# One block for the first group's routing and the second group's recurrent input; the late blocks' first norm moved into the routing

## The edit

Programs of a stage are collected in a `Part`, and `run` puts one or more of them into one block. The first group's routing and the second group's stage 1 share a block. The opening stage norms blocks 0 and 1 alone; the rows of blocks 2 to 4 are loaded after the first weights, and are squared, scaled (on ScalarE), transposed and evicted (on ScalarE) inside the routing, with transposes after the queries of heads 6 and 7 and after the last scores. The gates of the first group's routing keep their differences until the end of the routing; one exponential on all of them follows, and sums, reciprocals and products are done once in the second group's stage 5. The row fetches wait for the end of the routing and for the late transposes by semaphores, and count rows as planned rather than as used.

```diff
-        def block_():
-            return nc.Block(no_gpsimd_drain=True)
+        def run(*parts):
+            with nc.Block(no_gpsimd_drain=True) as block:
...
+                @block.tensor
+                def _(pe):
+                    for p in parts:
+                        if "tensor" in p.programs:
+                            p.programs["tensor"](pe)
...
+        def fetch_for(g_, columns):
+            planned[0] += columns
+            if columns:
+                fetch_rows(g_, planned[0] + RING)
...
# opening stage
-            0, [0, 1, 2, 3, 4], lambda tb: xs[:rows(tb), tb, :], xnT_part, 0, junk)
+            0, [0, 1], lambda tb: xs[:rows(tb), tb, :], xnT_part, 0, junk)
...
                 for a in range(2):
                     load_w(sp_, a, w_in[:, :, COL_L + HC * a:COL_L + HC * (a + 1)])
+                for tb in range(2, 5):
+                    sp_.dma_start(xs[:rows(tb), tb, :], xp[tb] if tb < TB else xsm).then_inc(s_x[tb], 16)
...
# stage 1 (g = 1: second group)
                 def _(pe):
+                    if g:
+                        pe.wait_ge(s_ev_x, 4 * nb)
                     for n in range(LB):
...
+                    if g:
+                        pe.wait_ge(s_l1, PH)
                     for c in range(8):
...
+                    if g:
+                        act.wait_ge(s_rel, 1)
+                        act.activation(gate0, gate0, ACT.Exp).then_inc(s_gexp, 1)
...
                     if columns:
-                        fetch_rows(g_, used[0] + sum(columns) + RING)
+                        g_.wait_ge(s_routed, 1)
+                        g_.wait_ge(s_tr, 4 * (4 + NBG[1]))
+                        fetch_for(g_, sum(columns))
...
# stage 5, second group, VectorE
+                        v.wait_ge(s_gexp, 1)
+                        gates, sums = gate0.rearrange("p (h k) -> p h k", k=16), stats[:, 16:32]
+                        steps_v.did(v.tensor_reduce(sums, gates, AX.X, ALU.add))
+                        steps_v.settle()
+                        steps_v.did(v.reciprocal(sums, sums))
...
# stage 8, TensorE
+                    def turn_late(i):
+                        tb = late[i]
+                        pe.wait_ge(s_xs, before + i + 1)
+                        for q in range(4):
+                            n = 4 * i + q
+                            if n >= 2:
+                                pe.wait_ge(s_ev_x, n - 1)
+                            for j in range(4):
+                                d = 4 * q + j
+                                ins = pe.transpose(PS[:, 5 + 2 * (n % 2), j * P:j * P + rows(tb)],
+                                                   xs[:rows(tb), tb, d * P:(d + 1) * P], ident[:rows(tb), :rows(tb)])
+                            ins.then_inc(s_tr, 1)
+
                     for c in range(PH + 1):
                         if c < PH:
                             queries(c)
-                        if c:
+                        if c == PH:
+                            scores(c - 1)
+                        if c >= 6:
+                            turn_late(c - 6)
+                        if 0 < c < PH:
                             scores(c - 1)
...
# stage 8, ScalarE
+                    def take_late(i):
+                        tb = late[i]
+                        for q in range(4):
+                            n = 4 * i + q
+                            act.wait_ge(s_tr, 4 * before + n + 1)
+                            for j in range(4):
+                                d = 4 * q + j
+                                ins = act.activation(xnT_part(tb, d), PS[:, 5 + 2 * (n % 2), j * P:j * P + rows(tb)],
+                                                     ACT.Copy, scale=gT[:, d:d + 1])
+                            ins.then_inc(s_ev_x, 1)
...
-                        if c:
-                            act.wait_ge(s_rel, c)
-                            act.activation(gexp, rel, ACT.Exp).then_inc(s_gexp, 1)
+                        if c == 0:
+                            square(0)
+                        if c == 1:
+                            square(1)
+                            square(2)
+                        if c == 4:
+                            act.wait_ge(s_ms, 3)
+                            act.activation(rstd[:, 2:5], rstd[:, 2:5], ACT.Sqrt).then_inc(s_root, 1)
+                        if c == 5:
+                            act.wait_ge(s_rx, 1)
+                            for tb in late:
+                                act.activation(xs[:rows(tb), tb, :], xs[:rows(tb), tb, :], ACT.Copy,
+                                               scale=rstd[:rows(tb), tb:tb + 1]).then_inc(s_xs, 1)
+                        if c >= 6:
+                            take_late(c - 6)
...
# stage 8, VectorE, each head
-                        v.wait_ge(s_gexp, head + 1)
-                        did(v.tensor_reduce(gsum, gexp, AX.X, ALU.add))
-                        settle()
-                        did(v.reciprocal(gsum, gsum))
-                        settle()
-                        did(v.tensor_tensor(gate0.rearrange("p (b m) -> p b m", b=2)[:, :, cols],
-                                            gexp[:, 0:2], gsum[:, 0:2].unsqueeze(2).broadcast_to([P, 2, 16]), ALU.mult))
...
-            stage7(g, 8 if g else 0)
-            if g == 0:
-                stage8()
-        stage9()
+        run(stage7(0, 0))
+        run(stage8(), stage1(1, [6] + [8] * 8))
+        run(stage2(1, 4))
...
```

More of the change, by code:

```diff
@@ L85, in settle, with __init__, __enter__, __exit__ @@
         self.eng.wait_ge(self.sem, self.n)
+class Part:
+    def __init__(self):
+        self.programs = {}
+    def __enter__(self):
+        return self
+    def __exit__(self, *_):
+        return None
+    def sync(self, f):
+        self.programs["sync"] = f
+    def gpsimd(self, f):
+        self.programs["gpsimd"] = f
+    def tensor(self, f):
+        self.programs["tensor"] = f
+    def scalar(self, f):
+        self.programs["scalar"] = f
+    def vector(self, f):
+        self.programs["vector"] = f
 TBS = [[0, 1], [2, 3, 4]]
@@ L162, in rows, with _ @@
             return P if tb < TB else NS
-        def block_():
-            return nc.Block(no_gpsimd_drain=True)
+        def run(*parts):
+            with nc.Block(no_gpsimd_drain=True) as block:
+                @block.sync
+                def _(sp_):
+                    for p in parts:
+                        if "sync" in p.programs:
+                            p.programs["sync"](sp_)
+                @block.gpsimd
+                def _(g_):
+                    for p in parts:
+                        if "gpsimd" in p.programs:
+                            p.programs["gpsimd"](g_)
+                @block.tensor
+                def _(pe):
+                    for p in parts:
+                        if "tensor" in p.programs:
+                            p.programs["tensor"](pe)
+                @block.scalar
+                def _(act):
+                    for p in parts:
+                        if "scalar" in p.programs:
+                            p.programs["scalar"](act)
+                @block.vector
+                def _(v):
+                    for p in parts:
+                        if "vector" in p.programs:
+                            p.programs["vector"](v)
         steps_v = Steps(nc.vector, sem("vector_steps"))
@@ L204, in build_trunk @@
         s_route = sem("late_heads_routed")
-        fetched, used = [0], [0]
+        fetched, used, planned = [0], [0], [0]
         SLOT = [c % RING if c < RING_END else (c - RING_END) % RING2 for c in range(N_COLS)]
@@ L294, in transposed_norm @@
         def transposed_norm(k, tbs, src, dst, gcol, junk2):
-            before = (0, 5, 7)[k]
+            before = (0, 2, 4, 7)[k]
+            first = (0, 2, None, 4)[k]
             nb, lo = len(tbs), tbs[0]
@@ L346, in turn @@
                     if i:
-                        pe.wait_ge((s_ev_a, s_ev_v)[q % 2], 2 * (before + i - 1) + q // 2 + 1)
+                        pe.wait_ge((s_ev_a, s_ev_v)[q % 2], 2 * (first + i - 1) + q // 2 + 1)
                     for j in range(4):
@@ L360, in build_trunk @@
         squares, evac_scalar, scale, scale_block, evac_vector, turn = transposed_norm(
-            0, [0, 1, 2, 3, 4], lambda tb: xs[:rows(tb), tb, :], xnT_part, 0, junk)
-        with block_() as block:
+            0, [0, 1], lambda tb: xs[:rows(tb), tb, :], xnT_part, 0, junk)
+        stage0 = Part()
+        with stage0 as block:
             @block.sync
             def _(sp_):
-                for tb in range(5):
-                    sp_.dma_start(xs[:rows(tb), tb, :], xp[tb] if tb < TB else xsm).then_inc(s_x[tb], 16)
+                for tb in range(2):
+                    sp_.dma_start(xs[:, tb, :], xp[tb]).then_inc(s_x[tb], 16)
                     if tb == 0:
@@ L399, in _ @@
                 ins.then_inc(s_lamw, 1)
-                for tb in range(5):
-                    scale_block(v, tb, xs[:rows(tb), tb, :])
```

(113 more changed lines are left out.)

## The program it belongs to

```python
xn  = rms_norm(x, norm1_g)
q, k, v, xl, ga, gl = split(xn @ w_in)          # xl: input of the recurrent branch
att = diff_attend(rope(q), rope(k), v)          # sample rows also read a paged cache
lru, conv_state, h_t = rg_lru(causal_conv(xl))  # gates, then a scan over time
h   = x + (sigmoid(ga) * (att @ w_att_up) + sigmoid(gl) * (lru @ w_lru_up)) @ w_out
z   = rms_norm(h, norm2_g)
# PEER: 8 heads, each with two sets of 128 keys
s1, s2 = (z @ peer_wq) halves @ peer_k1.T, peer_k2.T
eid, best = top16 of (top16(s1) + top16(s2))    # 128 experts a row
gate = softmax(best)                            # over the 16 of a head
coef = gate * gelu(peer_u[eid] . z)
y    = rms_norm(h + sum(coef * peer_v[eid]), final_g)
```

## Where the time went without the edit

| | before |
|---|---|
| median of three executions | 4191.24 us (4186.77 to 4196.37) |
| profiled execution | 4189.86 us |
| its span | 4187.0 us |
| TensorE busy | 3376.7 us (81%) |
| VectorE busy | 2650.6 us (63%) |
| ScalarE busy | 610.6 us (15%) |
| GpSimd busy | 1479.7 us (35%) |
| mean transfer rate | 315 GB/s |

### One profiled run, no edit

One profiled execution on the slowest core, in us unless ns is written; L12 is line 12 of the kernel. 1 busy time (PEld: TensorE's weight loads), 2 busy tenths in 40 slices (PEclk: granted clock), 3 DMA queues, 4 the chain that ended last, 5 costly groups with the idle time before them and its releaser, 6 DMA issues. The chain is left out here.

```text
span 4187.0 us, 33125 instructions
## 1 busy us (share of the span) xinstructions
PE 3376.7 (81%) x12703; PEld 2271.8 (54%) x12703; DVE 2650.6 (63%) x3869; ACT 610.6 (15%) x1517; POOL 1479.7 (35%) x868
## 2 busy tenths in 40 slices
PE   7979999959856998889998693123899996899990
PEld 6868888847644333367776562112544446544430
DVE  2250000666998566465555689998677679865668
ACT  2430000101222222200000101222200014200010
POOL 0000000013556555234445445885233322322236
PEclk9989999979978899899999896555799995799995
DMA  5425444457988999989989787997599998899999
GB/s 164 139 91 161 148 154 148 139 203 274 400 315 336 418 416 419 358 316 361 366 329 362 296 319 304 421 416 296 224 418 422 422 366 288 311 423 423 423 423 374
DMA packets 367903, 1317.39 MB, mean 315 GB/s; under 512 B 19541, under 2 KB 237302, under 8 KB 238594
## 3 DMA queue, kind: packets, MB, share of 16 engines
q0 software_dynamic: 124416, 939.58, 55.4%
q1 hardware_dynamic: 242542, 375.35, 25.4%
q10 hardware_dynamic: 788, 0.36, 0.0%
HBM read 1308.38 MB, written 6.83 MB: 314 GB/s over the span
## 5 line engine op out<-in xcount | busy, mean ns | idle before, releaser
L231 POOL DMA_INDIRECT area<-in_peer_u_dram,area x544 | 953.4, 1753 | 1942.0 <-POOLq L1329 898.7
L242 DVE CUSTOM_DVE_ANT_0 area<-area 128x2048 f32<-128x2048 f32 x544 | 1229.1, 2289 | 283.3 <-DMA area<-in_peer_u_dram,area 279.2
L1720 PE MATMUL PS<-area 128*128 128x512 f32 x2048 | 879.3, 592 | 0.0
L248 DVE SCALAR_TENSOR_TENSOR area<-area 128x2048 f32<-128x2048 f32 x288 | 677.0, 2351 | 193.5 <-DMA area<-in_peer_v_dram,area 167.6
L231 POOL DMA_INDIRECT area<-in_peer_v_dram,area x288 | 482.5, 1676 | 689.2 <-DVE area L248 573.5
L1720 PEld LDWEIGHTS PS<-area 128*128 128x128 f32 x2048 | 389.1, 190 | 489.8 <-issue 489.8
L1706 PE MATMUL PS<-area 128*128 128x64 f32 x1024 | 243.0, 425 | 332.8 <-issue 232.6
L1134 PE MATMUL PS<-area 128*128 128x256 f32 (+1 forms) x2048 | 476.9, 395 | 5.0 <-DVE area L1168 5.0
L1134 PEld LDWEIGHTS PS<-area 128*128 128x128 f32 x2048 | 392.1, 192 | 87.5 <-DVE area L1168 5.9
L1706 PEld LDWEIGHTS PS<-area 128*128 128x128 f32 x1024 | 225.7, 329 | 351.2 <-issue 260.8
L1183 DVE TENSOR_TENSOR area<-area,PS 128x256 f32<-128x256 f32 (+1 forms) x32 | 14.0, 438 | 459.7 <-PE PS L1144 459.7
(11 more groups left out here) (296 smaller groups left out, 2584.0 us busy)
## 6 DMA issues: line engine op xcount, KB each, us to landing
area<-in_peer_v_dram SPq DMA_DIRECT2D x128, 1024.0 KB, 9.1
area<-in_w_in_dram SPq DMA_DIRECT2D x56, 2048.0 KB, 8.3
area<-in_w_out_dram SPq DMA_DIRECT2D x16, 2048.0 KB, 8.8
area<-in_peer_wq_dram SPq DMA_DIRECT2D x16, 2048.0 KB, 9.0
area<-in_w_att_up_dram SPq DMA_DIRECT2D x16, 1024.0 KB, 5.6
area<-in_w_lru_up_dram SPq DMA_DIRECT2D x16, 1024.0 KB, 8.1
area<-in_peer_u_dram,area POOLq DMA_INDIRECT x544, 10.0
area<-in_x_prompt_dram SPq DMA_DIRECT2D x8, 1024.0 KB, 7.3
```

Source lines behind the costliest of these rows:

```text
L231: g_.indirect_dma_start(ring[SLOT[c]], None, io[("peer_u", "peer_v")[table]][0], bass.IndirectOffsetOnAxis(ap=slot_col(eid0, eid1, tb, j), ...
L242: v.tensor_tensor_reduce(row, row, Xn[(0, 1, 0, 0, 1)[tb]], 1.0, 0.0, ALU.mult, ALU.add, act).then_inc(s_used, 1)
L248: v.scalar_tensor_tensor(dst, row, act, dst, ALU.mult, ALU.add).then_inc(s_used, 1)
L1720: ins = pe.matmul(PS[:, 4 * b + q, :], spread[i // 32][:, i % 32, P * b:P * (b + 1)], vrows[n % 3][:, 512 * q:512 * (q + 1)], start=False, ...
```

## Measured

The edit saved 0.83% of the run time.

| | before | after |
|---|---|---|
| median, measured together (4 runs each) | 4189.01 us | 4154.99 us (4151.27 to 4159.21) |
| profiled execution | 4189.86 us | 4156.97 us |
| its span | 4187.0 us | 4155.2 us |
| TensorE busy | 3376.7 us | 3363.7 us |
| VectorE busy | 2650.6 us | 2640.1 us |

The ratio after to before is 0.9917, 95% interval 0.9905 to 0.993: 34 us faster.

What follows compares the result with a forecast made beforehand. Two stretches were taken to set the end: the opening, where TensorE waits for the first norm, and the recurrent input's eight tiles. 16 + 32 - 1 = 47 us off 4191 gave 4144 us, range 4126 to 4164.

Steps and rivals of the forecast that it cites:

- The opening: Start of the kernel: norming two blocks instead of five lets the first projection start at 27 instead of 43.18, 16 us saved.
- The late blocks' transposes: Between the routing's last queries: two turns of about 4.5 us delay the last heads; routing and first rows some 6 us later.
- That delay is off the path: Before the second group's convolution: VectorE idles 54.0 us until the eight tiles are evicted, so later routing and rows cost nothing.
- The tiles can start 22.4 us sooner: Recurrent input's eight tiles in the joint block: start at about 876 instead of 898.40, 13 us after the last scores.
- One weight load meets the burst of row fetches: In the eight tiles: one load still meets the row fetches, some 4 us; end at 942 instead of 974.1, 32 us saved.
- Gates scaled once later: Second group's stage 5: scaling the first group's routing gates once there costs 1 us.
- What follows moves as a whole: After the eight tiles: the rest of the kernel shifts as a whole with their earlier end.
- The strongest way to a slower end: Row burst starves the last two weight loads by 25 us each, turns cost 10 us a block: 4200 us; slower 0.03.

## Review

### Why the prediction was right in sign and range, and 13 us too hopeful

The forecast was 4144 us, 47 less than 4191; the change brought 34.0 us (4189.01 to 4154.99), and the new time lies inside the range that was given. Two causes made the gain: the opening is shorter, and the eight tiles of the recurrent input, which TensorE computes and the second group's convolution waits for, start during the routing. A run parts them: with the joint block alone undone the kernel took 4174.45 us: so 19.5 us are the joint block's. The other 14 (14.6 from 4189.01, 13.8 from the 4188.2 us of the kernel before beside that run) go by the traces to the opening, 18.6 us, less the 4.6 us by which the routing became longer. The sum 18.6 - 4.6 + 18.1 (the joint block in the end of the tiles) gives 32.1; the spans differ by 31.8.

- **The opening, forecast 16 us.** Right, a little low: the first projection starts 18.6 us earlier. The forecast allowed 10 us for two blocks' transposes and copies; from the first transpose to the first projection it took 7.7 us (16.93 to 24.63).
- **The late blocks' transposes, put between the last queries, delay the last heads, routing and rows by about 6 us.** Right in kind, a little high: the routing on VectorE took 123.9 us instead of 119.3, and the first row was fetched 16.0 us earlier than before, where the stretch as a whole was 19.5 ahead. The transposes of a full block held TensorE 3.4 us (826.83 to 830.19), not 4.5.
- **That delay is off the path.** Right: VectorE still stood 36.3 us before the convolution, waiting for the last tile, not for a row.
- **The tiles can start 22.4 us sooner (898.40 to 876).** Right: apart from the 19.5 us by which everything was ahead they started 25.2 us sooner.
- **One weight load meets the burst of row fetches and costs some 4 us; the tiles end 32 us sooner.** Here the forecast failed. One load was hit, as forecast, but the wait was 21.65 us, 17.7 more than the sum had. The tiles' own work was put too low as well: the forecast, 66 us from start to end, left 62 for it, and it took 67.0 (65.2 in the run without the wait). Of the 25.2 us of earlier start, 12.3 were left at the tiles' end (31.9 less the 19.5). The wait is what the load's landing takes beyond the two tiles in front of it, 15.5 us. Before the change the load was issued at 917.3, 18 us after the first row, late in the burst, landed in 23.2 us, and cost 7.76; I took that as the price of meeting the burst. After the change it was issued 3.5 us after the first row and had nearly the whole burst before it: 37.1 us from issue to landing, against 8.0 us with no rows. The term should have been sized by the burst, not by the wait of before: an estimate from the trace is twelve rows of 1 MB at about 400 GB/s (383 to 411 in its stretches), 31 us, and as long as they last this load gets about a tenth (9% of the bytes from 887 to 900 us; 12% for its queue, with the next load in it, from 900 to 912).
- **Gates scaled once later cost 1 us.** The three operations take 1.1 us on VectorE (0.41, 0.25 and 0.43); no run shows whether they are on the path.
- **What follows moves as a whole.** Right within 2 us: 31.9 us at the tiles' end, 32.8 at the second group's attention, 31.0 at the dense products, 31.8 at the end of the span.
- **The strongest way to a slower end: the burst starves the last two loads by 25 us each.** It came true for one load of the two, at 21.65 us.

So the mechanism was right and one term of the sum was far too small. That the time still lies in the range is owed to the range's width, and in part to luck: the opening gave 2.6 us more than forecast, and the tiles could start 2.8 us sooner.

Runs bear the cause of the shortfall out. Without that load (the last two tiles on old weights) the tiles ran through, and the kernel took 4142.08 us, 12.9 less. With the same load in pieces of 16 KB instead of 1 KB it landed in 12.1 us, and the kernel took 4145.93 us. In both, TensorE then waited for the next load, of the first projection chunk, 6.4 and 9.9 us; in the changed kernel that load was among the rows too, and its 28.9 us to landing were hidden behind the wait. With the row fetches held until the last load of the tiles had landed, TensorE waited 31.5 us for the next one, and the kernel took 4170.19 us: the collision isn't removed by a later burst, it only passes to the load that is in flight then.

Why so small a share? The load's pieces are 1 KB, and a row is 8 KB. In the changed kernel the load moved 0.44 MB beside 4.53 MB of rows in 13 us; in pieces of 16 KB it moved 2.10 MB beside 3.67 MB in 14 us. Fewer and longer pieces gave the load a larger share beside the rows, and the rows do not come first whatever the load is like: that much is shown. The long pieces also came from other addresses, and no run parts the size of a piece from that or from their number. The Trainium skill, "DMA: Bandwidth & Descriptors", section "Queues, rings and completion order", says that each engine of the DMA goes round the queues that have work and takes a packet of several descriptors from each. The trace agrees in direction: with longer pieces the load's share of the bytes rose from 9% to 36%. How many pieces went in a turn no run here shows.

### What to carry to other kernels

When work is moved earlier, ask what its loads will then be in the air with: a wait read from the old trace is the price of the old moment, not of the new one. Here a 2 MB load in 1 KB pieces beside rows of 8 KB landed when the burst ended (37.1 us), and where the rows went on it took 46.8 us. So size such a term by the bytes of the burst, and look at the load after it too, since taking one wait away handed the collision on in all three runs that tried. And work put into the idle time of one engine (late blocks' norm, first tiles under the routing) can pay even though it makes that stage longer: here 4.6 us in the routing were paid for 18.6 in the opening and 18.1 at the tiles' end.

### What was not expected of the hardware

A 2 MB weight load in 1 KB pieces took 8.0 us to land without row fetches and 37.1 us beside them; in 16 KB pieces it took 12.1 us beside them. After 21.65 us of waiting TensorE's granted clock was 0.53 from 924 to 930 us, and the 64 products that followed took 18.64 us, where 192 of the same form had taken 48.52 (16.2 for 64): that wait cost 2.4 us more than itself.
